# Weight chunks housed by lifetime, MoBA keys as one group by feature tiles, bias rows in eight copies

### Which function is being tuned?

```python
h = rmsnorm(x, norm_mix_pre)
(a_q, a_kc, a_vc, a_ks, a_vs, a_kw, a_vw, a_g,
 b_q, b_k, b_v, b_r, b_lr, c_q, c_k, c_v, mg) = jnp.split(h @ w_in, split_points, axis=-1)
o_a = nsa_mixer(...)      # compressed, selected and window attention, 8 heads, T5 bias
o_b = gla_mixer(...)      # chunked gated linear attention
o_c = moba_mixer(c_q, c_k, c_v, rel_c)   # 8 heads of 64, T5 bias
g = jax.nn.sigmoid(mg).reshape(b, s, N_BRANCHES, D_MODEL)
merged = (g[:, :, 0] * (o_a @ w_branch_a) + g[:, :, 1] * (o_b @ w_branch_b)
          + g[:, :, 2] * (o_c @ w_branch_c))
x = x + rmsnorm(merged @ w_out, norm_mix_post)
gate, up = jnp.split(rmsnorm(x, norm_ffn_pre) @ w_ffn_in, 2, axis=-1)
x = x + rmsnorm((jax.nn.silu(gate) * up) @ w_ffn_out, norm_ffn_post)
```

### Which lines change?

Each slot ("home") has a place, a gate (the event after which it may be filled for the first time) and, for five of them, an end (a later tensor takes the place over). Fifteen homes have no gate. A chunk gets the home that was opened earliest in the order of chunks. The landing semaphores go by chunk number modulo 20 instead of by slot, and a fetch waits for the landing of the chunk 20 before. Several small tensors move, some of the rows for the norms among them, whose loads now wait for the last attention maximum instead of the first attention unit. The keys of MoBA are one group `ck` of four chunks, two feature tiles each, into banks 0 to 3, evicted in a row at its end; the homes in `h_hi` and `h_lo` open chunk by chunk. `mg2` goes to bank 4 or 5. The bias rows are written in 8 copies, not 64, and the read takes 8 partitions of 8 head pairs in one transfer, not 64 partitions of one; there are 16 transfers either way.

```diff
-RAW_AT = [48, 52] + [173.8125 + 4 * s for s in range(7)]
-MID_AT = [114, 118, 122, 126, 149, 153, 159.25]
-MORE_AT = [4 * s for s in range(9)]
-MOST_AT = [74 + 4 * s for s in range(6)]
+HOMES = ([(kib, None, None) for kib in [48, 52, 69.8125] + [173.8125 + 4 * s for s in range(7)]]
+         + [(78, None, "ck"), (82, None, "ck"), (90, None, "cv"), (94, None, "cv"), (203.8125, None, "mg1")]
+         + [(163.75, "dist", None), (153, "w1v", None)]
+         + [(114 + 4 * s, "gv", None) for s in range(7)] + [(149, "cb", None), (158, "cb", None)]
+         + [(4 * j + 16 * low, f"ck{j}", None) for j in range(4) for low in range(2)] + [(32, "ck3", None)]
+         + [(74 + 4 * s, "attention", None) for s in range(6)])
+FLIGHT = 20
...
-          + [(f"ck{m}", P, 8, 8) for m in range(4)]
+          + [("ck", 512, 8, 2)]
...
+OPEN_AFTER = {None: -1, "dist": LAST["vc"], "w1v": LAST["w1v"], "gv": LAST["gv"], "cb": FIRST["cv"] + 4,
+              "attention": FIRST["mg2"] + 15, **{f"ck{j}": FIRST["ck"] + j for j in range(4)}}
+OPEN = [OPEN_AFTER[gate] for _, gate, _ in HOMES]
...
+    _s = min((s for s in range(N_SLOTS) if HOMES[s][2] is None or _c < LAST[HOMES[s][2]] - 3),
+             key=lambda s: (OPEN[s], s))
+    assert OPEN[_s] < _c
     SLOT.append(_s)
...
+    OPEN[_s] = _c if _c not in SPLIT_NO else max(_c - 5, SPLITS[max(0, SPLIT_NO[_c] - SPLIT_SLOTS)])
...
-        near_dram = nc.dram_tensor("near_bias", (16, OWN, N_NEAR), F32, kind="Internal").ap()
+        near_dram = nc.dram_tensor("near_bias", (16, 8, N_NEAR), F32, kind="Internal").ap()
...
         def landed(eng, c):
-            eng.wait_ge(w_in[SLOT[c]], 16 * (TURN[c] + 1))
+            eng.wait_ge(w_in[c % FLIGHT], 16 * (c // FLIGHT + 1))
...
             def fetch(c):
                 s, before = SLOT[c], BEFORE[c]
+                landed(sp, c - FLIGHT) if c >= FLIGHT else None
...
-            pool.dma_start(near_dram[:, :, :], near[:, :].unsqueeze(1).broadcast_to([16, OWN, N_NEAR])).then_inc(near_out, 16)
+            pool.dma_start(near_dram[:, :, :], near[:, :].unsqueeze(1).broadcast_to([16, 8, N_NEAR])).then_inc(near_out, 16)
...
-            for pair in range(8):
-                for a in range(2):
-                    head = head_of(pair, a)
-                    skewed = bass.AP(near_dram.tensor, head * OWN * N_NEAR + OWN - 1, [[N_NEAR - 1, OWN], [1, 256]])
-                    pool.dma_start(fullb[OWN * a:OWN * a + OWN, pair, 256:SEQ], skewed).then_inc(near_in, 16)
+            for first in range(0, P, 8):
+
+                skewed = bass.AP(near_dram.tensor, first // OWN * 64 * N_NEAR + OWN - 1 - first % OWN,
+                                 [[N_NEAR - 1, 8], [8 * N_NEAR, 8], [1, 256]])
+                pool.dma_start(fullb[first:first + 8, :, 256:SEQ], skewed).then_inc(near_in, 16)
...
-            pool.wait_ge(pv_done, 1)
+            pool.wait_ge(s_max, 2 * N_UNITS)
             for dst, src in ((wpost, rows_d[0]), (wfpre, rows_d[1]), (wfpost, rows_d[2]), (xo, x_own)):
...
+                if end == "ck":
+                    used(ve, c)
+                    for m in range(4):
+                        ve.tensor_tensor(ckT[:, m, :], bank[m][:, :], rrow[:, :], ALU.mult).then_inc(ck_out, 1)
...
-                if c == FIRST["mg2"]:
-                    te.wait_ge(v_out["cv"], NT)
...
+                elif g == "ck":
+                    if k0 == 0:
+                        te.wait_ge(v_out["cv"], NT)
+                    for k in range(kn):
+                        for m in range(4):
+                            mine = slice(cols * k + P * m, cols * k + P * m + P)
+                            last = three(bank[m][:, :], high[:, mine], low[:, mine], hh[:, k0 + k, :], hl[:, k0 + k, :],
+                                         k0 + k == 0, k0 + k == tiles - 1)
...
+                    if slot == 1:
+                        te.wait_ge(ck_out, 4)
```

More of the change, by code:

```diff
@@ L42 @@
 SBUF_BASE = 16512
-RAW_AT = [48, 52] + [173.8125 + 4 * s for s in range(7)]
-MID_AT = [114, 118, 122, 126, 149, 153, 159.25]
-MORE_AT = [4 * s for s in range(9)]
-MOST_AT = [74 + 4 * s for s in range(6)]
-RAW_SLOTS, N_SLOTS = len(RAW_AT), len(RAW_AT + MID_AT + MORE_AT + MOST_AT)
-FIRST_MID, FIRST_MORE, FIRST_MOST = RAW_SLOTS, len(RAW_AT + MID_AT), N_SLOTS - len(MOST_AT)
+HOMES = ([(kib, None, None) for kib in [48, 52, 69.8125] + [173.8125 + 4 * s for s in range(7)]]
[4 more added lines that the diff above has]
+         + [(74 + 4 * s, "attention", None) for s in range(6)])
+N_SLOTS = len(HOMES)
+FLIGHT = 20
 SPLIT_SLOTS, AHEAD = 2, 1
@@ L74 @@
 ORDER = ("av* kc gk0 mg0 mg0 gk1 vc ba* ks mg0 mg0 kw mg0 mg0 w1k w1v mg0 mg0 q* br* "
-         "xt* gv* cv mg1 mg1 cv mg1 mg1 cv mg1 mg1 cv mg1 mg1 ck0 ck1 ck2 ck3 mg2* wb* wa* wc* wo* "
+         "xt* gv* cv mg1 mg1 cv mg1 mg1 cv mg1 mg1 cv mg1 mg1 ck* mg2* wb* wa* wc* wo* "
          + " ".join(f"fi{f}*" for f in range(N_FI)) + " fo*").split()
@@ L97 @@
 SPLITS = [c for c in range(N_CHUNKS) if CHUNKS[c][0] in ("av", "gk0", "gk1", "xt", "cv", "kc", "vc", "ks", "kw")
-          or CHUNKS[c][0][:2] == "ck"]
+          or CHUNKS[c][0] == "ck"]
 PACKED = [c for c in range(N_CHUNKS) if CHUNKS[c][0] != "xt"]
@@ L105 @@
 for _n in range(SPLIT_SLOTS, len(SPLITS)):
[L106 to L114, removed]
-for _c in range(N_CHUNKS):
[L116 to L123, removed]
+    SPLIT_AT.setdefault(max(SPLITS[_n - SPLIT_SLOTS if _n < 4 else _n - AHEAD], SPLITS[_n] - 5), []).append(_n)
+OPEN_AFTER = {None: -1, "dist": LAST["vc"], "w1v": LAST["w1v"], "gv": LAST["gv"], "cb": FIRST["cv"] + 4,
+              "attention": FIRST["mg2"] + 15, **{f"ck{j}": FIRST["ck"] + j for j in range(4)}}
+OPEN = [OPEN_AFTER[gate] for _, gate, _ in HOMES]
+SLOT, BEFORE, _had = [], [], {}
+for _c in range(N_CHUNKS):
+    _s = min((s for s in range(N_SLOTS) if HOMES[s][2] is None or _c < LAST[HOMES[s][2]] - 3),
+             key=lambda s: (OPEN[s], s))
+    assert OPEN[_s] < _c
     SLOT.append(_s)
-    TURN.append(sum(s == _s for s in SLOT) - 1)
     BEFORE.append(_had.get(_s))
     _had[_s] = _c
-SINGLES = [g for g in sorted(FIRST, key=FIRST.get) if g not in ("av", "xt", "cv", "mg0", "mg2", "wo", "fo")]
+    OPEN[_s] = _c if _c not in SPLIT_NO else max(_c - 5, SPLITS[max(0, SPLIT_NO[_c] - SPLIT_SLOTS)])
+SINGLES = [g for g in sorted(FIRST, key=FIRST.get) if g not in ("av", "xt", "cv", "ck", "mg0", "wo", "fo")]
 JOINED = [g for g in SINGLES if g in ("ba", "q") or g[:2] == "fi"]
@@ L137 @@
 GROUP_END = {LAST[g]: g for g in FIRST}
-OUT_FAMILY = {g: {"ck": "ck", "mg": "mg", "wa": "branch", "wb": "branch", "wc": "branch"}.get(g[:2], g)
-              for g in ["mg0"] + SINGLES + ["mg2"] if g not in JOINED}
+OUT_FAMILY = {g: {"mg": "mg", "wa": "branch", "wb": "branch", "wc": "branch"}.get(g[:2], g)
+              for g in ["mg0"] + SINGLES if g not in JOINED}
 OUT_NO = {g: [f for f in OUT_FAMILY if OUT_FAMILY[f] == OUT_FAMILY[g]].index(g) + 1 for g in OUT_FAMILY}
@@ L162 @@
 N_CMP = 32
-S_GNORM, S_GB, S_W2, S_FAR, S_PEK, S_PEV, S_CK2, S_CV2, S_REL, S_BACK, S_END = (
-    0, 1, 3, 259, 267, 299, 331, 395, 459, 491, 507)
+S_GNORM, S_GB, S_W2, S_FAR, S_PEK, S_PEV, S_CK2, S_CV2, S_REL, S_BACK, S_FARREL, S_END = (
+    0, 1, 3, 259, 267, 299, 331, 395, 459, 491, 507, 523)
 DIST_ZERO, N_DIST, N_NEAR = 80, 640, 320
@@ L200, in program @@
         shapes = at(60, "shapes", [P, K_END])
[L201 to L209, removed]
+        small = at(63.125, "small", [P, S_END])
+        pads = at(65.3125, "pads", [P, SEQ + N_CMP])
+        stat = at(67.625, "stat", [P, 160])
+        minus_half = at(68.25, "minus_half", [P, 4])
+        ones = at(68.3125, "ones", [P, 1])
+        gates = at(68.375, "gates", [P, 24])
+        gexp = at(68.5, "gexp", [P, 24])
+        near = at(145.5, "near", [16, N_NEAR])
+        own_scale = at(69, "own_scale", [P, P + OWN])
         rrow = at(58, "x_rstd_rows", [P, SEQ])
@@ L241, in program @@
         kTown = gkT[:, :, OWN_AT:SEQ]
[L243 to L249, removed]
+        kx = at(153, "kx", [P, 2, 8, 68])
+        hid = at(157.25, "hid", [OWN, 6, P])
+        cbt = at(160.25, "cbt", [N_CMP, 4, P])
+        kcmp = at(67.4375, "kcmp", [P, N_CMP])
+        vcmp = at(162.25, "vcmp", [N_CMP, P])
+        cmpb = at(162.75, "cmpb", [P, 4, N_CMP])
+        pc = at(163.25, "pc", [P, 4, N_CMP])
         pcT = at(147, "pcT", [N_CMP, 512])
-        cst = at(70.625, "cst", [P, 4, 4])
-        dist = at(165.8125, "dist", [8, N_DIST])
+        cst = at(67.5625, "cst", [P, 4, 4])
+        dist = at(163.75, "dist", [8, N_DIST])
         qn = at(168.8125, "qn", [P, 4, OWN])
@@ L261, in program @@
         sig = at(201.8125, "sig", [P, 3, D // 2])
[L262 to L268, removed]
+        oa = at(144, "oa", [P, 4, OWN])
+        ob = at(146, "ob", [P, 4, OWN])
+        oc = at(145, "oc", [P, 4, OWN])
+        mrg = at(142, "mrg", [P, D // 2])
+        mtmp = at(108, "mtmp", [P, D // 2])
+        mrgT = at(110, "mrgT", [P, KD, OWN])
         act = at(36, "act", [P, NF, OWN])
```

(51 more changed lines are left out.)

### What does the profiler show before the change?

How to read it: one execution, slowest core, us unless ns; L and a number is a source line. 1 busy time by engine, 2 the same in 40 slices (tenths; PEclk the granted TensorE clock), 3 DMA queues, 4 the chain that set the end, 5 groups by cost and what they waited for, 6 DMA issues and landing times.

```text
span 318.6 us, 4036 instructions; the slowest of 8 cores (311.0 to 318.6 us)
## 1 busy us (share of the span) xinstructions
PE 271.6 (85%) x1570; PEld 158.5 (50%) x1570; DVE 113.4 (36%) x224; ACT 82.2 (26%) x145; POOL 41.0 (13%) x96
## 2 busy tenths in 40 slices
PE   0599999999974979999999999989699977676672
PEld 0598757778423977766688344533233311211110
DVE  0785634976934542114141676332300000000001
ACT  3763172310213232111430356540221110100000
POOL 0205900349440000000000030000000000000000
PEclk9999999999996899999999999999999999999999
DMA  6999799999999929659993599999999999999991
GB/s 155 307 318 294 164 101 249 234 274 218 281 342 334 321 96 235 228 164 277 340 330 142 166 288 308 331 333 336 322 286 342 332 327 339 314 323 338 323 335 34
DMA packets 24930, 85.87 MB, mean 270 GB/s; under 512 B 3112, under 2 KB 3240, under 8 KB 24912
## 3 DMA queue, kind: packets, MB, share of 16 engines
q1 hardware_dynamic: 23712, 82.13, 81.6%
q0 software_dynamic: 1200, 3.50, 6.7%
HBM read 84.02 MB, written 1.59 MB: 269 GB/s over the span
## 4 chain that ended last, share of the span: by engine, by line
PE 58%; issue 27%; DMA 7%; DVE 4%; ACT 2%; POOL 0%; SPq 0%; POOLq 0%; DVEq 0%
PE bank L1033 56%; DMA w_raw<-x_tokens 4%; DMA w_raw<-wpack 3%; PE bank L1179 2%; DVE kx L810 1%; ACT w_hi L527 1%; DVE mrg L986 0%; DVE mtmp L983 0%; ACT L671 0%; ACT uT L637 0%; POOL stat L503 0%; DVE w_lo L717 0%; DVE probs L759 0%; ACT probs L560 0%; DVE x L1025 0%
## 5 line engine op out<-in xcount | busy, mean ns | idle before, releaser
L1033 PE MATMUL bank<-w_raw,h_own 128*64 128x512 f32 (+2 forms) x368 | 80.0, 557 | 8.7 <-DMA w_raw<-wpack 8.5
L1033 PEld LDWEIGHTS bank<-w_raw,h_own 128*64 128x64 f32 x368 | 24.0, 136 | 51.1 <-issue 26.2
L1033 PE MATMUL bank<-w_hi,h_lo 128*128 128x272 f32 (+1 forms) x64 | 23.4, 366 | 11.7 <-DVE w_lo L717 11.7
L1033 PE MATMUL bank<-h_hi,w_lo 128*128 128x512 f32 x80 | 31.9, 398 | 0.6 <-DVEq L813 0.6
L1033 PE MATMUL bank<-w_raw,act 128*64 128x512 f32 x88 | 23.7, 618 | 10.1 <-DMA w_raw<-wpack 10.1
L1033 PE MATMUL bank<-h_lo,w_hi 128*128 128x512 f32 x80 | 31.2, 390 | 0.0
L1033 PE MATMUL bank<-h_hi,w_hi 128*128 128x512 f32 x80 | 31.2, 390 | 0.0
L717 DVE TENSOR_TENSOR w_lo<-w_raw,w_hi 128x1024 fp32r<-128x1024 f32 (+2 forms) x17 | 21.2, 1244 | 24.4 <-ACT w_hi L527 24.2
L1033 PE MATMUL bank<-w_lo,h_hi 128*128 128x272 f32 (+1 forms) x64 | 22.8, 355 | 0.0
L1033 PE MATMUL bank<-w_hi,h_hi 128*128 128x272 f32 (+1 forms) x64 | 22.7, 355 | 0.0
L527 ACT ACTIVATE w_hi<-w_raw 128x1024 fp32r<-128x1024 f32 (+2 forms) x17 | 17.2, 1013 | 16.2 <-PE bank L1033 14.7
(11 more groups left out here) (227 smaller groups left out, 358.2 us busy)
## 6 DMA issues: line engine op xcount, KB each, us to landing
w_raw<-wpack SPq DMA_DIRECT2D x142, 512.0 KB, 16.9
xT<-x_features SPq DMA_DIRECT2D x4, 512.0 KB, 9.8
w_raw<-x_tokens SPq DMA_DIRECT2D x4, 512.0 KB, 12.7
near_bias<-near POOLq DMA_DIRECT2D x1, 1280.0 KB, 15.3
fullb<-near_bias POOLq DMA_DIRECT2D x16, 64.0 KB, 4.3
w_raw<-wpack SPq DMA_DIRECT2D x2, 420.0 KB, 17.8
w_raw<-wpack SPq DMA_DIRECT2D x2, 408.0 KB, 8.7
shapes<-shapes SPq DMA_DIRECT2D x1, 400.0 KB, 12.4
```

What stands on the lines that cost most here:

```text
L1033: return te.matmul(out, lhs, rhs, start=start, stop=stop, skip_group_check=True)
```

### How long did it take before?

| what | before |
|---|---|
| median of 3 runs | 320.61 us |
| the profiled execution, its time | 320.72 us |
| its span on the slowest core | 318.6 us (cores 311.0 to 318.6) |
| TensorE (PE) busy | 271.6 us, 85% |
| VectorE, ScalarE, GpSimd busy | 113.4, 82.2, 41.0 us |
| DMA | 85.87 MB, mean 270 GB/s |
| mean granted TensorE clock of the core | 0.987 |

### Faster or slower?

The kernel now needs 6.1% less time.

The changed kernel takes 301.46 us (median of 4 runs, 299.94 to 314.22) beside 320.6 us for the kernel before. The ratio is 0.939, 95% interval 0.935 to 0.944: 6% faster. A few runs in which the cores of one die showed a lower granted clock are left out of every ratio here. The slowest core's span went from 318.6 to 299.6 us, TensorE's busy time from 271.6 to 267.1 us, the bytes from 85.87 to 84.76 MB.

The account below looks back on a forecast made before the run. Two close limits, TensorE and transfers: 318.6 - 11.7 - 2.5 - 16 + 2 = 290 us, and 318.6 less 18 and 9 is 292; about 3 us for remaining waits and 2 over the span make 296 us, 287 to 306 in 8 of 10.

Parts of the forecast that it names:

- TensorE's waits for the last weights, about 16 us, would mostly go: At the kernel's tail: TensorE's waits for weight chunks, some 16 us, mostly vanish as the last chunks come sooner.
- The idle transfers would be filled by more homes that open early: In three windows of 16 us at shares 0.61, 0.62, 0.62: more homes fill about 18 us of idle transfers.
- 11.7 us of a wait for the split of the first xt chunk would be saved, with 2.5 us of low clock: At the first xt chunk, wait ending at 98.7 us: 11.7 us saved, plus about 2.5 us of low clock behind it.
- The first xt chunk would land when TensorE wants it: At xt, where the chunk was issued at 84 and landed at 97.5 us: chunks land about when TensorE wants them.
- 9 us of transfer time from the smaller bias write: At the 64 bias row copies: about 9 us of transfer time, of which about eight ninths of the bytes vanish.
- The outcome on the other side, no gain: Reads in 8 partitions land much later, filled gaps slow other cores: about 318 us; within 2% 0.06, slower 0.02.
- 2 us more for four evictions in a row: Ahead of the first attention maxima: four key evictions in a row, 0.69 us each, cost about 2 us more.
- 290.4 us were worked out for TensorE's span: Whole kernel, TensorE's sum: 318.6 - 11.7 - 2.5 - 16 + 2 = 290 us.
- the meeting of two limits: Whole kernel: where TensorE's and the transfers' limits meet, some waits of both stay, about 3 us.
- 5 us on top: Whole kernel: about 3 us of remaining waits, and 2 us by which a run's time lies over the span.
- The transfers' end, worked out as 292 us: Whole kernel, limit of the transfers: 318.6 less 18 for filled gaps and 9 for bias copies is 292 us.

### Why was the prediction right in its outcome, and which step of it failed?

**The main cause.** The kernel got 6% faster because weight chunks have more homes (15 at the start for 9, 36 in the last third for 31), which open sooner, so that the transfers no longer stand idle in the middle and the FFN's weights are there when TensorE wants them. With the old list of homes and all the rest of the change the kernel took 324.7 us beside 317.4 for the kernel before, ratio 1.022; with the change complete the ratio is 0.939. The new homes were not run with the rest of the kernel as it was before, so what the other parts add beside them is open, but for the smaller bias write, which adds nothing that can be measured. Of the 19.0 us by which the span fell, 18.4 lie behind the first maximum of attention, where TensorE's waits for weight chunks (`w_raw`) fell from 16.7 us (behind 225 us) to 1.9. The rest there is busy time: behind 224 us it fell from 70.3 to 66.2 us for the same matmuls, whose ends the profile models. The weights moved by 208 us go with it: 48.37 MB before, 51.76 with five lasting homes less, 53.49 with the homes in the split input opened late, 54.45 with the whole change, while the stretch from the first maximum to the end took 140.5, 131.1, 126.5 and 122.1 us. At 335 GB/s the missing megabytes are 18.1, 8.0 and 2.9 us, beside 18.4, 9.0 and 4.4 measured.

**TensorE's waits for the last weights, about 16 us, would mostly go: right.** The stretch from the first maximum to the end became 18.4 us shorter.

**The idle transfers would be filled by more homes that open early: right, and both halves count.** The shares of 0.61, 0.62 and 0.62 at 112, 128 and 160 us became 1.01, 1.00 and 0.91. The filling is not whole: at 144 us the share fell from 1.01 to 0.71 and at 192 us from 0.97 to 0.76, so that over 112 to 208 us the idle time of the transfers fell by 11 us, not by the 18 counted. With the same gates but five lasting homes less, the ratio was 0.979; with all homes, but those in the split input opened after the last key chunk, 0.961; with nine homes at the start and not fifteen, 0.973. These losses of 4.0, 2.2 and 3.4% of the time before aren't independent and don't add up to the 8.3% of all homes together.

**11.7 us of a wait for the split of the first xt chunk would be saved, with 2.5 us of low clock: this step failed.** I had joined two lines. The list of waits gives 11.7 us, once, without a time; the chain of waits has a transfer of the xt chunk that ends at 97.5 us with its split behind it. The 11.7 us are the wait of the kernel's first matmul, from 0 to 11.67 us, and the changed kernel has it too (12.27 us). TensorE stood 4.0 us at xt, and some 2 us in pieces for the q and br chunks ahead of it. So there were about 6 us of standing to be had, with the 2.5 us of low clock some 8.5, and not 14; the change won 1.45 us of them. The chain tells how long the work that ended last took, a transfer among it; it doesn't tell that an engine stood idle for that long. TensorE was busy with other chunks for most of the 13.4 us of that transfer.

**The first xt chunk would land when TensorE wants it: wrong.** It was issued 8.4 us sooner (75.7 against 84.1 us) and took 17.1 us, not 13.4, so it landed at 92.8 us, not 97.5. Meanwhile its split had moved ahead of a copy in ScalarE's order: the copy of q's product out of its bank, which TensorE transposes next. Splits now stood up to 5 chunks ahead of their use, not 4. ScalarE waited for the chunk, and TensorE for ScalarE, 4.4 us on the slowest core (0.6 to 4.4 us over the eight). With splits at most 4 chunks ahead TensorE's wait for the copy was gone and one of 2.1 us stood at xt; the kernel took 296.8 us, a ratio of 0.936 against 0.939, which the runs don't tell apart.

**9 us of transfer time from the smaller bias write: worth nothing.** With 64 copies and the old reads, all else as changed, the kernel took 298.0 us, ratio 0.938. The slow write lies at 36 to 53 us there, and around 64 us the transfers stand still in both kernels (0 to 2 GB/s), while SyncE waits for the split that frees a home, so time saved ahead of that is spent waiting. And the reads by 8 partitions slowed the other transfers, 241 GB/s against 307 from 67 to 93 us. The bytes had been counted a little high as well, as eight ninths of the write: 64 copies made 8 are seven eighths, 1280 KB made 160. The outcome on the other side, no gain, had been tied to these reads landing late. They did, and GpSimd waited 11.0 us for them (4.7 before), but TensorE had no wait for the bias.

**2 us more for four evictions in a row: mis-sized.** The evictions take 2.1 us, but from the first uT product to the first maximum the way grew only from 60.5 to 61.4 us.

**The sum.** 290.4 us were worked out for TensorE's span, and 299.6 measured. Of the 28.2 us that it took off, 14.2 were the misread wait, which gave 1.45; the tail gave 2.4 us more than counted and the evictions cost 1.1 less: 28.2 - 14.2 + 1.45 + 2.4 + 1.1 = 18.95, the measured 19.0. That 296 us came near 301.5 is in part luck: 3.5 us of the 12.75 that were missing at xt came from two other terms, and 3 more had been put on for the meeting of two limits. (290 or 292 us with 5 us on top are 295 or 297; 296 lies between.) The transfers' end, worked out as 292 us, counted the 9 us of bias; without them it is 300.6, but its 18 us of filled gaps were only in part those 11.

### What carries over to other kernels?

Where the end of a kernel waits for weights at a full DMA share, the time is lost earlier, where the transfers stood idle; count the megabytes of weights moved at a fixed instant, and give the queue every buffer as soon as its tenant dies, sorted by when it opens. A long wait in a list has to be found in the timeline before it is given a cause: "once, 11.7 us" was the kernel's start. In an engine with one order of work, a preparation placed far ahead of its use blocks all behind it when its data comes late (4.4 us of TensorE here, for a copy of 0.67 us); the deeper the look-ahead, the earlier the data must be.

### What did the runs show of the hardware that was not expected?

**Reads into 8 partitions slow the others as well.** Each of the 16 reads of 64 KB took 10.9 us to land with 8 partitions, and 7.7 with 64 partitions in the kernel that was otherwise the same but for the write of the rows. With 64 partitions in the kernel before they took 4.3 us, so the fuller queue of the changed kernel has a part in the 10.9 too. Over the eight cores the times are 6.9 to 11.7 us with 8 partitions and 5.2 to 7.7 with 64, and the rates from 67 to 93 us 241 to 272 and 307 to 325 GB/s. For the same 1.05 MB on the slowest core their queue had 768 packets and 23.1% of the engines' time from 67 to 93 us, not 512 and 17.8%. The weights' own packets slowed too: 5.17 MB in 79.7% of the engines' time against 6.88 MB in 82.4%, that is 249 against 321 GB/s of that time (5.17 / (0.797 x 26 us)). The Trainium skill, "DMA: Bandwidth & Descriptors", section "Why a DMA increments its semaphore by 16 and not by 1", says that the number of engines of a transfer is the largest, up to 16, that divides the slowest dimension of both sides. By that rule the reads by 8 partitions run on 8 engines each, and those by 64 on 16; the landing times agree in direction, and no view shown here splits the queues by engine.

**A short stand of TensorE can bring the lower clock with it.** In the changed kernel TensorE stood for 4.45 us up to 94.6 us, and the granted clock of the next stretches was (windows of 4 us, clock ahead of the DMA share):

```profile
92.00:96.00 4.00, 1.39 (x6) 1.01 (x8) 1.87 (x2) 1.72 (x2) 3.52 (x4) 0.74 1.04 393
96.00:100.00 4.00, 4.00 (x22) 2.15 (x20) 0.52 (x2) 0.00 (x0) 2.97 (x5) 0.50 0.98 303
100.00:104.00 4.00, 4.00 (x31) 3.18 (x27) 1.44 (x2) 1.46 (x2) 0.00 (x0) 0.90 0.98 310
```

0.50 is the lower of the two levels, 1.2 GHz. With the splits 4 chunks ahead, where the longest stand there was 2.1 us, the same three windows show 1.00 throughout:

```profile
92.00:96.00 4.00, 1.91 (x18) 1.41 (x15) 2.34 (x4) 1.59 (x3) 2.44 (x4) 1.00 1.02 393
96.00:100.00 4.00, 4.00 (x34) 3.60 (x33) 3.53 (x3) 1.55 (x2) 4.00 (x5) 1.00 1.05 350
100.00:104.00 4.00, 2.94 (x25) 2.76 (x24) 3.60 (x6) 1.15 (x1) 0.35 (x1) 1.00 0.99 307
```

The length of one stand does not tell it alone. With 64 copies of the bias rows TensorE stood for 2.3 us there, and the clock of 92 to 96 us was 0.58. From 224 to 228 us TensorE was busy for 2.21 of 4 us before and 2.39 after, and the clock of that window and the next was 1.00 and 1.00 before, 0.88 and 0.69 after.

**The ceiling of the transfers.** With all eight cores loading, one core moved 326 GB/s before and 335 after from 208 to 290 us at a share of 1.00. The Trainium skill, "HBM Reference", section "Specifications (TRN2)", gives about 358 GB/s for each core of a pair that share a memory; the measured rate lies 6% under it. In the last 18 us of those 82 the changed kernel moved 358 GB/s.
